# Two-layer decoder trunk with routed experts: the first lot of a layer expert by expert, and the round branch ahead of the last lot

**Profiler page.** How to read it: one execution, slowest core, us unless ns; L and a number is a source line. 1 busy time by engine, 2 the same in 40 slices (tenths; PEclk the granted TensorE clock), 3 DMA queues, 4 the chain that set the end, 5 groups by cost and what they waited for, 6 DMA issues and landing times.

```text
span 765.6 us, 8194 instructions
## 1 busy us (share of the span) xinstructions
PE 615.4 (80%) x3276; PEld 319.3 (42%) x3276; DVE 260.7 (34%) x739; ACT 121.6 (16%) x276; POOL 10.8 (1%) x12
## 2 busy tenths in 40 slices
PE   5997796999776955964999987996999685875953
PEld 4886444434322312311876845445433231322311
DVE  2237614544404404212100038305444422403304
ACT  2026603100100100101100036303101000100101
POOL 1030000000000000000000000000000000000000
PEclk9999999999978989878899997798999888987977
DMA  9993296099999999999844350493199999999991
GB/s 363 422 377 137 77 418 274 5 412 416 422 413 417 420 414 418 418 416 427 318 173 157 117 212 1 151 393 116 64 421 415 419 416 415 420 416 417 418 379 58
DMA packets 41199, 240.42 MB, mean 314 GB/s; under 512 B 3792, under 2 KB 3984, under 8 KB 22976
## 3 DMA queue, kind: packets, MB, share of 16 engines
q1 hardware_dynamic: 39296, 233.09, 75.2%
q0 software_dynamic: 1600, 6.32, 2.2%
q10 hardware_dynamic: 256, 0.37, 0.2%
HBM read 238.69 MB, written 4.22 MB: 317 GB/s over the span
## 4 chain that ended last, share of the span: by engine, by line
PE 48%; DMA 21%; SPq 18%; DVE 8%; issue 3%; ACT 2%; DVEq 0%; ACTq 0%
PE bank L1204 27%; DMA ring<-in_up 20%; PE bank L677 17%; SPq L768 13%; SPq L774 5%; PE bank L1220 2%; DVE ring L1113 1%; DVE u L1025 1%; DMA h<-in_x 1%; ACT u L898 1%; DVE ring L1131 0%; PE bank L1366 0%; PE bank L699 0%; ACT ring L951 0%; DVE ring L1142 0%
## 5 line engine op out<-in xcount | busy, mean ns | idle before, releaser
L677 PE MATMUL bank<-ring,uT 128*32 128x512 f32 x1024 | 133.7, 681 | 82.9 <-DMA ring<-in_up 82.0
L677 PEld LDWEIGHTS bank<-ring,uT 128*32 128x32 f32 x1024 | 38.6, 124 | 175.4 <-issue 175.4
L1204 PE MATMUL bank<-uT,ring 128*128 128x256 f32 x400 | 87.5, 381 | 0.0
L1204 PEld LDWEIGHTS bank<-uT,ring 128*128 128x128 f32 x400 | 76.3, 191 | 10.8 <-issue 0.6
L652 DVE TENSOR_TENSOR silhs<-silhs,bank 128x256 f32<-128x256 f32 x16 | 6.7, 422 | 209.0 <-ACT silhs L493 209.0
L677 PE MATMUL bank<-uT,wT 128*128 128x512 f32 x128 | 63.0, 615 | 0.2
L677 PE MATMUL bank<-u,sel 128*128 128x512 f32 x128 | 59.2, 605 | 1.6 <-DVE sel L616 1.6
L677 PE MATMUL bank<-ring,hT 128*32 128x512 f32 x512 | 58.3, 595 | 1.0 <-DVE hT L656 1.0
L1204 PE MATMUL bank<-ring,u 128*128 128x512 f32 x128 | 55.5, 594 | 0.0
L493 ACT ACTIVATE silhs<-bank 128x256 f32<-128x256 f32 x16 | 6.1, 384 | 287.6 <-PE bank L677 287.6
L668 DVE TENSOR_TENSOR h<-h,bank 128x512 f32<-128x512 f32 x64 | 44.0, 688 | 16.3 <-PE bank L677 16.3
(11 more groups left out here) (135 smaller groups left out, 518.9 us busy)
## 6 DMA issues: line engine op xcount, KB each, us to landing
ring<-in_gate SPq DMA_DIRECT2D x64, 1024.0 KB, 20.4
ring<-in_up SPq DMA_DIRECT2D x64, 1024.0 KB, 20.6
ring<-in_down SPq DMA_DIRECT2D x64, 1024.0 KB, 23.1
ring<-in_stream SPq DMA_DIRECT2D x12, 2048.0 KB, 25.6
bias_rows<-short_rows POOLq DMA_DIRECT2D x2, 1536.0 KB, 28.8
ring<-in_stream SPq DMA_DIRECT2D x2, 1024.0 KB, 8.4
ring<-bias_rows POOLq DMA_DIRECT2D x2, 1024.0 KB, 16.5
h<-in_x SPq DMA_DIRECT2D x2, 512.0 KB, 4.4
```

The costliest lines, as they stand in the source:

```text
L677: return nc.tensor.matmul(o, lhsT, rhs, start=start, stop=stop, **kw)
L1204: return carry(nc.tensor.matmul(o, lhsT, rhs, start=start, stop=stop, **kw))
```

**Timings so far.**

- time, median of 3 runs: 767.5 us (764.32 to 769.1)
- profiled execution: time / span: 767.51 us / 765.6 us
- TensorE matmuls (PE) busy: 615.4 us (80%)
- VectorE (DVE) busy: 260.7 us (34%)
- ScalarE (ACT) busy: 121.6 us (16%)
- moved by DMA: 240.42 MB, mean 314 GB/s
- chain that ended last: PE 48%, DMA 21%, DMA issue of SyncE (SPq) 18%, DVE 8%
- gate and up matmuls `bank<-ring,uT`: 133.7 us busy, x1024; 82.0 us idle before them until DMA landed

**Task.**

```python
def chunk(args):                    # 128 tokens; cc: weight of each expert for each token, mostly 0
    xc, cc = args
    h = jax.nn.silu(jnp.einsum('nd,edf->nef', xc, w_gate)) * jnp.einsum('nd,edf->nef', xc, w_up)
    h = h * cc[..., None].astype(h.dtype)
    return jnp.einsum('nef,efd->nd', h, w_down)

# w_gate, w_up: (2, 32, 1024, 256)   w_down: (2, 32, 256, 1024)
...
for layer in range(DEPTH):
    u = rms_norm(h, norm_mix[layer])
    h = h + (even_mixer(...) if layer % 2 == 0 else odd_mixer(...))
    u = rms_norm(h, norm_ffn[layer])
    h = h + hier_moe(u, ...)
return rms_norm(h, norm_final)
```

**Modification.** In lot 0 of each layer gate and up run one expert after the other. The eight depth slices of an expert go round the four column groups (slices k and k+4 accumulate in group k%4), into a PSUM bank of the expert's own (banks 4 to 7), and the expert's slot is released behind its eighth matmul. ScalarE copies each bank to SBUF, and one matmul with a constant 128 x 32 matrix of ones and zeros adds the four partial sums into the expert's 32 rows of bank 0. Silu then waits for these sums. Lots 1 to 6 are as before. The read of the round count and the branch come ahead of lot 7, which stands in both arms. The constant is loaded with the others.

```diff
+    parts["stack"] = (p % SLOTS == np.arange(SLOTS)[None]).astype(np.float32)
...
+        part = [view(uT, D + e * HALF, [HALF]) if e < 2 else view(scratch, (e - 2) * HALF, [HALF]) for e in range(LOT)]
...
         def act_lot(act, q, g, it):
-            q.up_done(act, g, it)
+            if q in main and g == 0:
+                for e in range(LOT):
+                    A.spent(act, q.key(0, e))
+                    nc.scalar.activation(part[e], bank[4 + e][:, :], ACT.Copy).then_inc(sem("part_ready"), 1)
+                act.wait_ge(sem("summed"), q.l + 1)
+            else:
+                q.up_done(act, g, it)
             nc.scalar.activation(sil, bank[0][:, 0:FE], ACT.Silu).then_inc(q.silu_ready, 1)
...
+        def pe_split_experts(pe, q, it):
+
+            for hf in range(2):
+                pe.wait_ge(q.x_ready, it * 2 + hf + 1)
+            for e in range(LOT):
+                q.landed(pe, 0, e, it)
+                w = q.weights(0, e).rearrange("p (w k f) -> p k w f", w=2, k=KD)
+                for k in range(KD):
+                    cg = SLOTS * (k % 4)
+                    ins = mm_(bank[4 + e][cg:cg + SLOTS, :].rearrange("p (w f) -> p w f", w=2),
+                              xg[:, k, e * SLOTS:(e + 1) * SLOTS], w[:, k], k < 4, k >= 4)
+                q.used(ins, 0, e)
+            for e in range(LOT):
+                pe.wait_ge(sem("part_ready"), q.l * LOT + e + 1)
+                ins = mm_(bank[0][e * SLOTS:(e + 1) * SLOTS, :], c("stack"), part[e], True, True)
+            ins.then_inc(sem("summed"), 1)
...
-                pe_lots(pe, main[l], LOTS * l)
+                pe_lots(pe, main[l], LOTS * l, range(LOTS - 1))
                 pe.wait_ge(sem("rounds_known"), l + 1)
                 r_end = pe.value_load(nrounds[0:1, 0:1], min_val=1, max_val=ROUNDS)
                 with pe.If(r_end > 1):
+                    pe_lots(pe, main[l], LOTS * l, range(LOTS - 1, LOTS))
                     pe.sem_inc(more[l].up_freed, 1)
                     pe.sem_inc(more[l].down_freed, 1)
                     pe.wait_ge(main[l].added, LOTS * (l + 1) * 4)
                     with pe.Fori(1, r_end) as r:
-                        pe_lots(pe, more[l], (r - 1) * LOTS)
+                        pe_lots(pe, more[l], (r - 1) * LOTS, range(LOTS))
                 with pe.Else():
-                    pe.nop()
+                    pe_lots(pe, main[l], LOTS * l, range(LOTS - 1, LOTS))
```

More of the change, by code:

```diff
@@ L292, in trunk @@
         ys = view(uT, D, [2, HALF])
-        part = view(uT, D, [2, HALF])
+        lp = view(uT, D, [2, HALF])
+        part = [view(uT, D + e * HALF, [HALF]) if e < 2 else view(scratch, (e - 2) * HALF, [HALF]) for e in range(LOT)]
         sil, hs = silhs[:, 0, :], silhs[:, 1, :]
@@ L489, in act_tokens, with act_lots @@
                                  ACT.Copy).then_inc(q.xt1_ready, 1)
-        def act_lot(act, q, g, it):
-            q.up_done(act, g, it)
+        def act_lots(act, q, it0, some):
+            for g in some:
+                if g == 0:
+                    act_tokens(act, q, it0)
+                act_lot(act, q, g, it0 + g)
+        def act_lot(act, q, g, it):
+            if q in main and g == 0:
[5 more added lines that the diff above has]
+                q.up_done(act, g, it)
             nc.scalar.activation(sil, bank[0][:, 0:FE], ACT.Silu).then_inc(q.silu_ready, 1)
@@ L506, in route @@
             src = B.read(dve, ("route parts", l))
-            V.tensor_copy(part[0:NR, 0, 0:T], src[0:NR, 0:T]).then_inc(sem("logits0_ready"), 1)
+            V.tensor_copy(lp[0:NR, 0, 0:T], src[0:NR, 0:T]).then_inc(sem("logits0_ready"), 1)
             src = B.read(dve, ("route", l))
@@ L642, in dve_turned, with dve_lots @@
                                 gain[:, ks].unsqueeze(2).broadcast_to([P, 4, P]), ALU.mult).then_inc(q.x_ready, 1)
[L644 to L649, removed]
+        def dve_lots(dve, V, q, it0, some):
+            for g in some:
                 it = it0 + g
+                if g == 0:
+                    dve_tokens(dve, V, q, it0)
+                    dve_turned(dve, V, q, 0, it0)
+                    pick(dve, V, q, it0 + 1)
                 dve.wait_ge(q.silu_ready, it + 1)
@@ L701, in pe_turn_tokens @@
                 ins.then_inc(q.x_moved, 1)
[L703 to L707, removed]
-                it = it0 + g
[L709 to L715, removed]
-                    for e in range(LOT):
[L717 to L721, removed]
+        def pe_split_experts(pe, q, it):
[13 more added lines that the diff above has]
+            ins.then_inc(sem("summed"), 1)
@@ new lines, in pe_lots @@
+        def pe_lots(pe, q, it0, some):
+            for g in some:
+                it = it0 + g
+                if g == 0:
+                    pe_tokens(pe, q, it0)
+                    pe_turn_tokens(pe, q, it0)
+                if q in main and g == 0:
+                    pe_split_experts(pe, q, it)
+                else:
+                    ws = []
+                    for e in range(LOT):
+                        q.landed(pe, g, e, it)
+                        ws.append(q.weights(g, e).rearrange("p (w k f) -> p k w f", w=2, k=KD))
+                    for k in range(KD):
+                        if k % 4 == 0:
+                            pe.wait_ge(q.x_ready, it * 2 + (k // 4 + 1))
+                        for e in range(LOT):
+                            ce = e * SLOTS
+                            ins = mm_(bank[0][ce:ce + SLOTS, :].rearrange("p (w f) -> p w f", w=2),
+                                      xg[:, k, ce:ce + SLOTS], ws[e][:, k], k == 0, k == KD - 1)
+                            if k == KD - 1:
+                                q.used(ins, g, e)
@@ L975, in _ @@
                 src = B.read(act, ("route parts", l))
-                nc.scalar.activation(part[0:NR, 0, T:2 * T], src[HD:HD + NR, 0:T], ACT.Copy)\
+                nc.scalar.activation(lp[0:NR, 0, T:2 * T], src[HD:HD + NR, 0:T], ACT.Copy)\
                   .then_inc(sem("logits1_ready"), 1)
@@ L983, in _ @@
                 nc.scalar.activation(st[:, 12:14], st[:, 10:12], ACT.Exp).then_inc(sem("gapexp_ready"), 1)
[L985 to L990, removed]
+                act_lots(act, main[l], LOTS * l, range(LOTS - 1))
                 act.wait_ge(sem("rounds_known"), l + 1)
@@ L993, in _ @@
                 with act.If(r_end > 1):
+                    act_lots(act, main[l], LOTS * l, range(LOTS - 1, LOTS))
                     with act.Fori(1, r_end) as r:
-                        lots(more[l], (r - 1) * LOTS)
+                        act_lots(act, more[l], (r - 1) * LOTS, range(LOTS))
                 with act.Else():
-                    act.nop()
+                    act_lots(act, main[l], LOTS * l, range(LOTS - 1, LOTS))
             norm_half(2 * DEPTH)
@@ L1168, in _ @@
                 count_rounds(dve, V, l, step)
-                dve_lots(dve, V, main[l], LOTS * l)
+                dve_lots(dve, V, main[l], LOTS * l, range(LOTS - 1))
                 dve.wait_ge(sem("rounds_known"), l + 1)
@@ L1172, in _ @@
                 with dve.If(r_end > 1):
+                    dve_lots(dve, V, main[l], LOTS * l, range(LOTS - 1, LOTS))
                     with dve.Fori(1, r_end) as r:
@@ L1175, in _ @@
                         pick(dve, V, more[l], (r - 1) * LOTS)
-                        dve_lots(dve, V, more[l], (r - 1) * LOTS)
+                        dve_lots(dve, V, more[l], (r - 1) * LOTS, range(LOTS))
                         dve.wait_ge(more[l].added, r * (LOTS * 4))
@@ L1420, in _ @@
                     for which in range(2):
-                        ins = mm(o[:, tt * HD:tt * HD + NR], part[0:NR, 0, which * T + tt * P:which * T + (tt + 1) * P],
+                        ins = mm(o[:, tt * HD:tt * HD + NR], lp[0:NR, 0, which * T + tt * P:which * T + (tt + 1) * P],
                                  ident[0:NR, 0:NR], which == 0, which == 1)
```

**Estimate beforehand.** The prediction took the weight stream to bound the expert stage, with DMA engines fully busy at 417 GB/s. Its sum was 767.5 - 9 (earlier restart) - 8 (branch) = 750.5 us, range 745 to 758.

**Outcome.** New time over old: 0.9764, so faster.

The kernel after the change takes 749.44 us (median of 6 runs, 748.8 to 750.59) against 768.15 us before in the same comparison: a ratio of 0.9764, with a 95% interval of 0.9742 to 0.9785. That is 18.7 us less. The profiled execution has a span of 747.3 us, 18.3 us less than before; its parts follow.

The account below looks back on a forecast made before the run.

Parts of the forecast that it names:

- an earlier restart of the weight stream: Expert stage of both layers: an earlier first slot release moves the whole stream and the layer's end; gain 9 us.
- taking the branch off the end of each layer: After the last addition: round count load and branch, 6.14 and 2.80 us, fall into the wait for weights; gain 8 us.
- the first release: First lot: expert 0 needs 16 of 64 instructions and releases its slot near 146.7, 4.7 us earlier.
- The remainder of the branch: Before VectorE's memset at each layer's end: perhaps 0.4 us remains of each idle time.
- A partial sum's copy: First lot: four copies of about 1.06 us each, by the scratch copy, help delay the first silu.
- Silu was delayed: First lot: copies, a table load and summing matmuls delay the first silu by an estimated 3 us.
- the later release of the first lot's down slots: First lot: down slots come free later by as much as silu, 3 us, still ahead of the stream.
- The way to end slower: Last lot behind a jump: slow TensorE instructions, some three more 6.14 us stalls per layer, about 785 us; slower by over 1%: 0.03.

**Why the prediction was right, and which terms were off.**

The forecast was 750.5 us, from two gains: 9 us by an earlier restart of the weight stream, 8 us by taking the branch off the end of each layer. Measured were 749.44 us against 768.15 us, 18.7 us less where 17 were forecast. In the traces the expert stages give 9.3 us and the branches 8.8 us, so both steps held, and both gains came out somewhat above their forecast.

**The main cause, first half: the stream restarts earlier.** Between 130 and 137 us the DMA engines of the kernel before moved nothing, because all ten slots were full; after the restart they were fully busy at 417 GB/s until the layer's end. From the first transfer to the last addition such a stage takes a fixed time, 203.8 to 204.1 us in both layers before and after, so its start sets its end. (Without the branch ahead of the last lot, and with that lot at a higher granted clock, it was 202.9 us.) The prediction put the first release 4.7 us earlier; by the traces the first transfer came 7.9 us after the tokens before and 3.4 after the change, 4.5 us earlier, and the time from the tokens to the last addition fell by 4.4 and 4.9 us. The 4.9 us of layer 1 are in part chance: its last lot started 4.6 us earlier, its 64 matmuls took 1.1 us less at a higher granted clock (0.82 instead of 0.73), and 0.8 us went to a wait for down weights. With the first lot expert by expert and the branch left where it was, the kernel took 756.99 us, 10.9 less than before. With the whole change but the four slots released by the last expert's matmuls, it took 759.47 us: 10.0 us were lost again although order, copies and sums stayed. So the release is the cause and not the order of the matmuls, whose 64 instructions took 7.07 us in either order. The Trainium skill's page TensorEngine Tiling (Array Packing), section Key Properties, says that tiles work independently, each loading weights and multiplying beside the others; the trace agrees, with 64 matmuls of 592 ns each (the median) in 7.07 us, whether a column group holds an expert or a pair of depth slices.

**The main cause, second half: the branch leaves the path.** In the kernel before VectorE stood 6.14 us and 2.80 us between its last addition and the memset that releases everything else, with no releaser in the profile. The prediction read this as the read of the round count and the branch, and expected some 0.4 us of each to remain. After the change the memset follows the addition within 0.1 us, and the stretch shrank by 6.1 and 2.7 us, 8.8 in all. With the branch moved and the first lot left as it was, the kernel took 758.91 us, 9.0 less than before. Without any branch on the three engines it took 748.49 us, 1 us less than the change, which the intervals do not tell apart. In layer 0 the last lot starts 188.3 us after the first tokens without a branch and 188.4 with it: up to there the wait for weights, in which TensorE stands 7.8 us ahead of the last lot, hides the branch. It is not wholly free. In layer 1 of the change TensorE waits 1.29 us for the last down weights, and the down matmuls start 0.8 us later after the first tokens than without the branch, where no such wait shows.

**What was off.** The remainder of the branch was put at 0.8 us in all, at the end of the layers; there it is nearly nothing, and what does come back, the 0.8 us in layer 1, comes as the wait for down weights, which the prediction did not have. A partial sum's copy was priced at 1.06 us after a copy of the same size; it took 0.60 us. The copy it was taken from writes in a permuted order; that this is the reason, no run shows. Silu was delayed by 2.4 us instead of 3; what it waits for at the end is its table load (1.28 us), which starts behind the last copy at 153.34 and ends 0.2 us after the last sum. Neither lay on the path: the DMA share stayed at 1.00 or more from 150 to 330 us, so the later release of the first lot's down slots cost nothing.

**The way to end slower** that was named, TensorE's instructions arriving slowly behind the jump (about 785 us; three stalls of 6.14 us in each of two layers on 750.5 us are rather 787), did not come about. In the kernel with the branch moved alone, TensorE was idle 7.73 us ahead of the last lot, until its weights landed, and the lot's 64 matmuls in layer 0 then took 9.46 us, the same as in the kernel before.

**What to carry to other kernels.**

Where a stage streams weights through a full ring, look for the time in which the DMA engines stand still before it, and for the first release that ends it: splitting the first piece of work so that one slot comes free early moves the whole stage, and some microseconds of extra copies and sums beside it cost nothing here, as the stream stayed fed. A branch at the end of a stage is paid on the path, here 2.8 us with quiet DMA engines and 6.1 with busy ones; placed ahead of a wait that is longer than itself, all but at most 1 us of it was gone. Price each part from the stretch where it acts, and give each of them a run alone.

**What the runs showed of the hardware.**

The same branch on VectorE took 6.14 us while the DMA engines were fully busy (420 GB/s from 356.1 to 362.2 us), 2.80 us in layer 1 where they were nearly idle (9 GB/s), and 3.10 us in layer 0 once the next layer's input weights were held back until the experts were done (DMA share 0.03), with VectorE's code unchanged. With the first lot alone changed it was 6.70 us under the busy stream (412 GB/s) and 3.12 us in the quiet (8 GB/s). The Trainium skill's page Runtime: NRT & Kernel Launch, section Instruction fetch mechanics, says that a taken branch to a target outside the loaded window has to fetch the target by DMA before execution goes on. The trace agrees in that a busy stream doubles the time. The two DMA queues of the kind "instruction" moved 31 and 16 packets in the kernels before and after, and 26 and 12 with the branch and the further rounds left out of the three engines. No run here shows which fetch belongs to the branch, or parts it from the read of the round count.

The last lot runs at a lower granted clock behind TensorE's wait. Its 64 matmuls took 9.44 us in layer 0 and 8.55 us in layer 1 after the change, and 8.44 us in layer 0 without the branch; the granted clock was 0.75, 0.82 and 0.84 of full speed (two levels, 1.2 and 2.4 GHz, mixed in these stretches), and in the first lot, with TensorE busy before, 1.00 and 7.07 us. This spread of about 1 us in a layer is as large as the 1 us between the medians of the change and the kernel without the branch.
